# Stationary operands of 128 columns, 32 of them zero, in the expert matmuls

**Profiler page.** One profiled execution on the slowest core, in us unless ns is written; L12 is line 12 of the kernel. 1 busy time (PEld: TensorE's weight loads), 2 busy tenths in 40 slices (PEclk: granted clock), 3 DMA queues, 4 the chain that ended last, 5 costly groups with the idle time before them and its releaser, 6 DMA issues.

```text
span 2129.5 us, 27210 instructions
## 1 busy us (share of the span) xinstructions
PE 2047.3 (96%) x9878; PEld 1486.2 (70%) x9878; DVE 1660.7 (78%) x1348; ACT 1294.2 (61%) x1131; POOL 181.9 (9%) x115
## 2 busy tenths in 40 slices
PE   6999999999779999999999999999999999999996
PEld 4767767678557777777777777777777777777775
DVE  4533857574658888888888888888888888888887
ACT  4213212552247777777777777777777777777775
POOL 1000312110010101010010101001010101101010
PEclk8999999999889999999999999999999999999998
DMA  7225223414669999999999999999999999999994
GB/s 201 92 104 188 70 72 119 166 48 161 229 225 372 359 385 368 382 373 369 384 367 385 368 381 372 370 384 370 385 366 382 370 378 375 370 383 366 385 368 183
DMA packets 310264, 637.60 MB, mean 299 GB/s; under 512 B 19272, under 2 KB 83144, under 8 KB 308682
## 3 DMA queue, kind: packets, MB, share of 16 engines
q1 hardware_dynamic: 306506, 624.00, 80.8%
q0 software_dynamic: 3712, 12.98, 2.5%
HBM read 610.20 MB, written 26.74 MB: 299 GB/s over the span
## 4 chain that ended last, share of the span: by engine, by line
PE 89%; DVE 6%; ACT 1%; issue 1%; DMA 1%; POOL 0%; SPq 0%; DVEq 0%; ACTq 0%; POOLq 0%
PE bank L926 23%; PE bank L924 23%; PE bank L925 23%; PE bank L647 5%; PE bank L727 3%; PE bank L840 2%; PE bank L658 2%; PE bank L737 2%; PE bank L781 2%; PE bank L963 1%; DVE ysum_sample L1418 1%; PE bank L756 1%; PE bank L768 1%; PE bank L705 1%; PE bank L918 1%
## 5 line engine op out<-in xcount | busy, mean ns | idle before, releaser
L1678 DVE TENSOR_TENSOR split_ring<-breg,split_ring 128x2048 fp32r<-128x2048 f32 x525 | 1202.1, 2290 | 198.8 <-ACT split_ring L1234 198.8
L1234 ACT CAST split_ring<-breg 128x2048 fp32r<-128x2048 f32 x525 | 1004.3, 1913 | 399.7 <-PE bank L926 399.7
L924 PE MATMUL bank<-split_ring,xe_split 128*96 128x512 f32 (+1 forms) x1536 | 583.0, 380 | 1.6 <-DVE xe_split L1689 1.6
L926 PE MATMUL bank<-split_ring,xe_split 128*96 128x512 f32 (+1 forms) x1536 | 578.8, 377 | 0.0
L925 PE MATMUL bank<-split_ring,xe_split 128*96 128x512 f32 (+1 forms) x1536 | 574.7, 374 | 0.0
L926 PEld LDWEIGHTS bank<-split_ring,xe_split 128*96 128x96 f32 x1536 | 248.2, 162 | 90.7
L925 PEld LDWEIGHTS bank<-split_ring,xe_split 128*96 128x96 f32 x1536 | 249.3, 162 | 86.2 <-issue 0.2
L924 PEld LDWEIGHTS bank<-split_ring,xe_split 128*96 128x96 f32 x1536 | 248.5, 162 | 85.6 <-DVE xe_split L1689 1.9
L924 PE MATMUL bank<-split_ring,ht_split 128*96 128x512 f32 x704 | 277.7, 395 | 1.5 <-DVE ht_split L1696 1.5
L926 PE MATMUL bank<-split_ring,ht_split 128*96 128x512 f32 x704 | 276.8, 393 | 0.0
L925 PE MATMUL bank<-split_ring,ht_split 128*96 128x512 f32 x704 | 276.1, 392 | 0.0
(11 more groups left out here) (217 smaller groups left out, 1676.7 us busy)
## 6 DMA issues: line engine op xcount, KB each, us to landing
breg<-in_w_down SPq DMA_DIRECT2D x176, 1024.0 KB, 7.1
breg<-in_w_up SPq DMA_DIRECT2D x175, 1024.0 KB, 7.3
breg<-in_w_gate SPq DMA_DIRECT2D x174, 1024.0 KB, 6.6
w_raw<-in_w_in SPq DMA_DIRECT2D x24, 512.0 KB, 4.2
filter_spectra<-kf_out SPq DMA_DIRECT2D x6, 1024.0 KB, 5.6
kf<-filter_spectra SPq DMA_DIRECT2D x6, 1024.0 KB, 6.2
w_out_raw<-in_w_out SPq DMA_DIRECT2D x4, 1024.0 KB, 6.6
bias<-in_attn_bias SPq DMA_DIRECT2D x8, 448.0 KB, 5.9
```

Of the source, the lines that this page charges most:

```text
L924: pe.matmul(out, x_hi, w_hi, start=start, stop=False)
L926: return pe.matmul(out, x_lo, w_hi, start=False, stop=stop)
L1234: act.copy(sp_unit[n % SPLIT_RING][0], raw[slot]).then_inc(hi_done, 1)
L1678: dve.tensor_tensor(sp_unit[s][1], raw[later_place(n, e)[0]], sp_unit[s][0].bitcast(F32), ALU.subtract).then_inc(lo_done, 1)
```

**Old kernel.**

| what | value |
|---|---|
| median of 3 executions | 2133.84 us (2129.87 to 2136.3) |
| span of the profiled execution | 2129.5 us |
| TensorE busy, share of the span | 96% |
| VectorE busy | 78% |
| ScalarE busy | 61% |
| share of the chain that ended last, lines 924 to 926 | 69% |
| HBM traffic over the span | 299 GB/s |

**Reference program.**

```python
def expert_choice_ffn(x, w_router, w_gate, w_up, w_down):
    ...
    cap = EC_CAPACITY * N // N_EXPERTS           # 32 tokens of the first group, 64 of the second
    affinity = jax.nn.softmax((xt @ w_router).astype(jnp.float32), axis=-1)
    gates, idx = lax.top_k(affinity.T, cap)
    def one_expert(args):
        ids, g, wg, wu, wd = args
        xe = xt[ids]
        hdn = jax.nn.silu(xe @ wg) * (xe @ wu)    # 1024 -> 2816
        return (hdn @ wd) * g[:, None].astype(x.dtype)   # 2816 -> 1024
    ye = lax.map(one_expert, (idx, gates, w_gate, w_up, w_down))   # 16 experts
    ...
```

**Patch.** The buffers of the expert rows and of the activated rows get a pitch of 128 columns, of which 96 hold data. GpSimd writes zeros into the other 32 once, behind the first gather's issue, and TensorE waits for that before the first expert. The matmuls take all 128 columns as stationary operand and write 128 output partitions; readers still take the first 96. Two buffers lie elsewhere in the on-chip memory.

```diff
-        xe_split = region("xe_split", 8, 6, F32R)
-        ht_split = region("ht_split", 14, 3, F32R)
+        xe_split = region("xe_split", 96, 8, F32R)
+        ht_split = region("ht_split", 8, 4, F32R)
...
-        xeT = [xe_split[:, part * KD * SLOTS:(part + 1) * KD * SLOTS].rearrange("p (k s) -> p k s", k=KD)
+        xeT = [xe_split[:, part * KD * P:(part + 1) * KD * P].rearrange("p (k s) -> p k s", k=KD)
                for part in range(2)]
-        hsT = [ht_split[:, part * 4 * SLOTS:(part + 1) * 4 * SLOTS].rearrange("p (j s) -> p j s", j=4)
+        hsT = [ht_split[:, part * 4 * P:(part + 1) * 4 * P].rearrange("p (j s) -> p j s", j=4)
                for part in range(2)]
+        spare_columns = [split_part.rearrange("p (n s) -> p n s", s=P)[:, :, SLOTS:P] for split_part in (xe_split, ht_split)]
...
-                            mm = three_passes(bank[4 + half][0:SLOTS, :], hsT[0][:, jj, :], hsT[1][:, jj, :],
+                            mm = three_passes(bank[4 + half][:, :], hsT[0][:, jj, :], hsT[1][:, jj, :],
...
-                    out = bank["gu".index(kind)][0:SLOTS, 0:WIDTHS[c]]
+                    out = bank["gu".index(kind)][:, 0:WIDTHS[c]]
...
             pe.wait_ge(xe_done, 1)
+            pe.wait_ge(spare_zero, 2)
...
-                    act.copy(xeT[0][:, 4 * half:4 * half + 4, :], cols(6 + half, 4, SLOTS)).then_inc(xe_hi, 1)
+                    act.copy(xeT[0][:, 4 * half:4 * half + 4, 0:SLOTS], cols(6 + half, 4, SLOTS)).then_inc(xe_hi, 1)
...
-                act.copy(hsT[0][:, 0:2 * PARTS[c], :], cols(2, 2 * PARTS[c], SLOTS)).then_inc(hs_hi, 1)
+                act.copy(hsT[0][:, 0:2 * PARTS[c], 0:SLOTS], cols(2, 2 * PARTS[c], SLOTS)).then_inc(hs_hi, 1)
...
             gather(chosen_done, 1, idxT[:, 0:1])
+            for spare in spare_columns:
+                pool.memset(spare.bitcast(F32), 0.0).then_inc(spare_zero, 1)
```

More of the change, by code:

```diff
@@ L319, in encoder @@
         pool_step, gathered, scattered, gate_set = (sem(n) for n in ("pool_step", "gathered", "scattered", "gate_set"))
+        spare_zero = sem("spare_zero")
         xe_mm, xe_hi, xe_done = sem("xe_mm"), sem("xe_hi"), sem("xe_done")
@@ L933, in multiply_last @@
                     for j in range(2):
-                        mm = three_passes(bank[4 + half][0:SLOTS, :], hsT[0][:, j, :], hsT[1][:, j, :],
+                        mm = three_passes(bank[4 + half][:, :], hsT[0][:, j, :], hsT[1][:, j, :],
                                           w_hi[:, j, half * W:(half + 1) * W], w_lo[:, j, half * W:(half + 1) * W],
@@ L1688, in tokens_lo @@
                     ks = slice(4 * half, 4 * half + 4)
-                    ins = dve.tensor_tensor(xeT[1][:, ks, :], cols(6 + half, 4, SLOTS), xeT[0][:, ks, :].bitcast(F32),
+                    ins = dve.tensor_tensor(xeT[1][:, ks, 0:SLOTS], cols(6 + half, 4, SLOTS),
+                                            xeT[0][:, ks, 0:SLOTS].bitcast(F32),
                                             ALU.subtract)
@@ L1695, in hidden_lo @@
                 js = 2 * PARTS[c]
-                dve.tensor_tensor(hsT[1][:, 0:js, :], cols(2, js, SLOTS), hsT[0][:, 0:js, :].bitcast(F32),
+                dve.tensor_tensor(hsT[1][:, 0:js, 0:SLOTS], cols(2, js, SLOTS), hsT[0][:, 0:js, 0:SLOTS].bitcast(F32),
                                   ALU.subtract).then_inc(hs_done, 1)
```

**Outcome.** Change in run time: -0.78%.

The changed kernel takes 2117.2 us (median of 4 executions, 2115.36 to 2118.61) against 2132.47 us before (2129.87 to 2136.3): a ratio of 0.9922, 95% interval 0.9908 to 0.9936. It is 15.3 us, 0.8%, faster. The profiled spans are 2114.2 and 2129.5 us.

The account below looks back on a forecast made before the run. TensorE was taken to bound the kernel. 5,952 matmuls at 0.4 ns more give 2.4 us, the 768 narrower ones next to nothing, zeros and copies no term: about 2134 us, with a range of 2112 to 2142.

Parts of the forecast that it names:

- What bounds the kernel: Between 1000 and 1400 us TensorE is busy for all 400.00 us, so only the distance between matmul starts moves the time.
- The width makes no difference that these rows resolve.: Matmul starts: 231.2 ns apart with 96 stationary columns in the expert stream, 231.6 and 232.5 with 128 on lines 840 and 647.
- the sum's term of 0.4 ns more: Expert stream: 5,952 matmuls of 512 columns at 0.4 ns more each give 2.4 us.
- No row of a 128-column stream supports that: Said of 5 ns less per matmul distance with full operands: no profile row of a 128-column stream shows it.
- The load's length, and what it was taken to show: Weight loads grow from 162 to 192 ns, hidden under 231 ns of streaming; no faster way of loading full operands shows.
- way to a slower kernel: Longer loads stretch the expert stream to 232.5 ns: 7.7 us, about 2142 us. Slower by over 0.3%: chance 0.14.
- The small terms: Zeros written once beside the first gather's transfer; 768 narrower matmuls cost next to nothing; copies move the same elements.
- The way to a faster kernel: Part of 17.9 ns beyond 213.3 belongs to 96-column operands; 5 ns less: 30 us, 2104 us. Faster by over 0.3%: chance 0.24.

Follow-up runs that it names:

- run 228: Not a run's number: distances "run 228, 229, 231, 231 ns" in the changed kernel with operands and output partitions cut to 96; 2124.92 us, ratio 0.9964.

**Why the prediction was wrong.**

**The main cause.** The expert matmuls now take full stationary operands of 128 columns (the width) whose blocks start 512 bytes apart (the pitch), and only with both does the stream settle at 227 ns from one matmul's start to the next instead of some 231. The runs separate the two; the kernel before took 2132 to 2135 us beside them. With the buffers moved but width and pitch as before the kernel took 2134.22 us, no gain. With the pitch of 512 bytes and still 96 columns it took 2124.92 us, half of the gain, and with the full width on top 2117.2 us. With ones in place of the zeros it kept the gain (2113.47 us). The full width without the pitch brought nothing: at the old pitch of 384 bytes 2142.06 us, a loss of 0.5%, and at 640 bytes for the gate and up operands alone 2132.4 us. The distances agree. Averaged over the whole expert part, without the first ten steps after each break and without steps over 245 ns, they are 231.4 ns before, 230.0 with the pitch alone, 226.7 with both and 232.3 with the width at the old pitch; where only the gate and up operands had 640 bytes, they took 231.7 ns and the down operands 227.4.

**What bounds the kernel: right.** TensorE was forecast to set the end, so that only the distance between matmul starts counts. It stayed busy for all of a 400 us window at a granted clock of 1.00, with 1929 matmuls in it for 1904. The expert part got shorter by 16.0 us, which accounts for the whole gain. The transfers followed, from 374 to 379 GB/s.

**The step that failed: "The width makes no difference that these rows resolve."** From it came the sum's term of 0.4 ns more on each of 5,952 matmuls, 2.4 us; measured were 3.6 ns less, 21.2 us on 5,855 of them. The pitch, the other half of the change, had no term at all. The step compared 231.2 ns in the expert stream with 231.6 and 232.5 ns in two streams of 128 columns elsewhere in the kernel, the output projection (line 840) and the input projection (line 647). But these two means hold the slow starts of their streams. Of the twenty matmuls of the output projection that filled 4.79 us, the first two fill 0.71:

```profile
511.42 0.71 PE L840 MATMUL bank<-w_out_split,mix 128*128 128x512 f32 x2
```

The other eighteen add 4.08 us, about 227 ns each: the first step of 314 ns had hidden them in the mean. The four steps of the input projection lie right behind the first of their stream as well, and 232.5 is partly rounding; the unrounded starts give 231.8. Where that projection has run for a while, the trace of the kernel before shows the other value too:

```profile
64.56 0.39 PE L647 MATMUL bank<-h_low,w_in_split 128*128 128x512 f32 x1
...
66.65 0.39 PE L647 MATMUL bank<-h_low,w_in_split 128*128 128x512 f32 x1
...
67.55 0.61 PE L647 MATMUL bank<-h_high,w_in_split 128*128 128x512 f32 x2
...
69.59 0.39 PE L647 MATMUL bank<-h_high,w_in_split 128*128 128x512 f32 x1
```

From 64.56 to 66.65 are nine steps of 231.2 ns, and from 67.55 to 69.59 nine of 226.7 (from unrounded starts). On line 840 the median of 277 distances is 227 ns. The change puts the expert stream in the same state: behind the transposes that break it, its first steps take about 231 ns, the rest 227. In the stretch from 1008.74 us of the changed kernel these first nine distances are, to the nanosecond, those of the input projection from 64.56 us: 229, 234, 236, 224, 231, 235, 229, 232, 231. A long stream has to be compared with the settled part of another. "No row of a 128-column stream supports that", said of the way to a faster kernel, was false: the row of line 840 did, once its first step is taken off.

These two projections also tell of the pitch. The kernel's code places the blocks of the input projection 512 bytes apart and those of the output projection 1024, and both streams settle at 227 ns. So 512 itself is not needed; a multiple of it did as well.

**The load's length, and what it was taken to show: half right.** 189 ns against 162 were measured in the expert stream, hidden under 227 ns, as argued; the forecast way to a slower kernel, longer loads that stretch the stream to 232.5 ns, did not come. But the conclusion from the length of a load to the distance of matmuls does not hold: 120 columns load in 182 ns and give 233.4 ns, the slowest regular stream of all. The Trainium skill, "TensorE: Matmul & The Clock Gate", section "LDWEIGHTS (loading the stationary operand)", lets the load grow by one nanosecond per 1.2 columns; the trace agrees in the growth (27 ns for 32 columns) but not in the length, 189 ns for 128 columns where an estimate by that section of the Trainium skill gives 107. The Trainium skill, same title, section "Weight-path perf modes — Fast Weight Load (FWL) and DoubleRow", tells of a faster load for full operands of other types than fp32; the loads of 96, 120 and 128 columns here (162, 182, 189 ns) show no such drop at 128.

**The small terms.** The zeros were to cost nothing, and nearly they do: the two fills take 0.53 and 0.32 us on GpSimd, behind the issue of the first gather. The narrow matmuls (256 columns) were to cost "next to nothing": 752 distances grew from 118.1 to 119.9 ns, 1.4 us. Not in the sum was the start of each stream: behind the transposes the distance from the first matmul to the second grew from 289 to 321 ns, 3.1 us over 96 of them.

**The way to a faster kernel** said that part of the distance beyond 512 columns belongs to the operand of 96 columns, and priced it at 5 ns less, an estimated 30 us. The settled distance did fall by 5 ns, but the width that it named is half of the cause: without the pitch the full width was a loss. The starts of streams, eight more steps at about half the granted clock and a few waits near the end kept the mean gain to 3.6 ns (232.6 to 229.0), 21.2 us, of which the starts and the narrow chunk took 4.9 back. The measured time lies within the stated range, but the forecast was no change, and the only way to a faster kernel that the prediction named was this one, which it called unsupported.

**What stays open.** Why the pitch and the full width let the stream settle was not shown, nor why 120 columns are slower than 96. Nor was it tried whether a buffer that starts elsewhere within its 512 bytes behaves the same: in these kernels the buffers' starts all had the same remainder. So the distance between blocks cannot be told from where each block starts within 512 bytes. And each of the two kernels with the full width but another pitch had one more difference, low parts that start 128 bytes on in one, two regions in the other.

**What to carry to other kernels.**

Where a stream of matmuls with 4-byte operands keeps TensorE busy and reloads its stationary operand each time, try padding 96 columns to 128 and giving the blocks a pitch of 512 bytes: both together took 5 ns of 231 off the settled stream here, and the width without the pitch was a loss. Ones in the spare columns did as well as zeros. When two streams are compared in a trace, leave out the first ten steps of each.

**What was not expected of the hardware.**

The distance does not grow or shrink steadily with the width. With all blocks 512 bytes apart, settled streams take 226.7 ns with 128 columns, 230.0 with 96 and 233.4 with 120; at 2.4 GHz, the level of the granted clock of 1.00, that is about 544, 552 and 560 cycles for 512 columns, three values 8 cycles apart.

At the lower level of the clock the difference is gone. Where the expert part begins, behind waits of TensorE, matmuls of 512 columns come 427 ns apart at granted clocks of 0.50 to 0.53, with 96 columns in the kernel before and with 128 in the changed one.

The distances repeat. The medians by position in a stretch between the transposes are the same within 1 ns in the kernel before and in the kernel with its buffers moved. With 96 columns at the new pitch they run 228, 229, 231, 231 ns over and over. With 120 they repeat every seven steps, and with 128 they stay at 227 from the eighth step on.

The narrow matmuls go the other way: of 256 columns, they come 118.1 ns apart with 96 stationary columns at the old pitch and 119.9 with 128 at the new one.
